# Twenty lender rank slots instead of sixteen in the expert gather of a transformer layer on eight cores

**Profiler page.** How to read it: one execution, slowest core, us unless ns; L and a number is a source line. 1 busy time by engine, 2 the same in 40 slices (tenths; PEclk the granted TensorE clock), 3 DMA queues, 4 the chain that set the end, 5 groups by cost and what they waited for, 6 DMA issues and landing times.

```text
span 372.7 us, 5455 instructions; the slowest of 8 cores (366.9 to 372.7 us)
## 1 busy us (share of the span) xinstructions
PE 278.0 (75%) x2051; PEld 171.9 (46%) x2051; DVE 216.5 (58%) x473; ACT 112.7 (30%) x284; POOL 110.3 (30%) x100
## 2 busy tenths in 40 slices
PE   2978988738879968397388566179978977667776
PEld 1565667425445755375256311033425644343434
DVE  1231459882465149936989999989982212122245
ACT  3130413302223012103044163033546433333423
POOL 1000000791001129202603643243773644342000
PEclk9996989968998999869959966765999999998999
DMA  7999999999999999999998999999999999999992
GB/s 199 320 327 337 339 348 346 343 343 339 316 330 287 311 335 342 345 336 325 310 312 281 317 315 347 334 347 358 282 343 334 339 334 340 339 345 332 320 345 99
DMA packets 18162, 119.65 MB, mean 321 GB/s; under 512 B 2954, under 2 KB 3338, under 8 KB 4062
## 3 DMA queue, kind: packets, MB, share of 16 engines
q0 software_dynamic: 9744, 61.82, 49.5%
q1 hardware_dynamic: 8208, 57.28, 45.9%
q10 hardware_dynamic: 184, 0.20, 0.3%
HBM read 126.42 MB, written 0.26 MB: 340 GB/s over the span
## 4 chain that ended last, share of the span: by engine, by line
DVE 32%; PE 28%; DMA 27%; issue 5%; ACT 3%; another core or an unknown queue 2%; SPq 1%; POOL 0%; DVEq 0%; POOLq 0%
DMA ring<-in_experts,idx 21%; DVE ring L1201 7%; DMA ring<-in_ada_mix 7%; PE ps L1408 4%; DVE found L1123 4%; PE ps L1340 4%; DVE ring L853 4%; PE ps L1396 2%; DVE extra L1201 2%; PE ps L1492 1%; PE ps L1294 1%; PE ps L1461 1%; DVE hot_p L1181 1%; PE ps L1619 1%
## 5 line engine op out<-in xcount | busy, mean ns | idle before, releaser
L604 POOL DMA_INDIRECT ring<-in_experts,idx x44 | 51.8, 1177 | 62.4 <-PE ps L1619 36.1
L1619 PE MATMUL ps<-ring,diag 128*64 128x512 f32 x148 | 44.1, 704 | 22.5 <-ACT diag L785 22.5
L1201 DVE SCALAR_TENSOR_TENSOR ring<-ring,hf_tok 128x1024 f32<-128x1024 f32 x37 | 45.3, 1224 | 23.5 <-DMA ring<-in_experts,idx 21.1
L853 DVE SCALAR_TENSOR_TENSOR ring<-ring,silu_row 128x1024 f32<-128x1024 f32 x24 | 33.8, 1455 | 0.0
L1619 PEld LDWEIGHTS ps<-ring,diag 128*64 128x64 f32 x148 | 9.8, 154 | 48.6 <-ACT diag L785 42.5
L780 ACT ACTIVATE gel<-dot 128x1 f32<-128x1 f32 x48 | 9.7, 201 | 62.8 <-DVE ring L1201 44.3
L768 ACT ACTIVATE u_t<-ps 128x1024 f32<-128x1024 f32 x16 | 16.2, 1024 | 21.7 <-PE ps L1677 21.6
L1340 PE MATMUL ps<-w_kva,x_t 128*128 128x192 f32 x96 | 20.8, 375 | 2.0 <-DVE w_kva L872 2.0
L1619 PE MATMUL ps<-extra,diag 128*64 128x512 f32 x44 | 14.9, 782 | 8.5 <-ACT diag L785 8.1
L1340 PEld LDWEIGHTS ps<-w_kva,x_t 128*128 128x128 f32 x96 | 18.7, 221 | 4.8 <-issue 3.5
L1218 DVE TENSOR_TENSOR pair_diag<-ps,lent_g 128x128 f32<-128x128 f32 x8 | 2.3, 292 | 31.8 <-PE ps L1692 24.4
(11 more groups left out here) (307 smaller groups left out, 507.9 us busy)
## 6 DMA issues: line engine op xcount, KB each, us to landing
ring<-in_ada_rows SPq DMA_DIRECT2D x12, 1024.0 KB, 26.0
ring<-in_ada_mix SPq DMA_DIRECT2D x8, 1024.0 KB, 25.4
ring<-in_w_gate SPq DMA_DIRECT2D x8, 1024.0 KB, 28.3
ring<-in_wq SPq DMA_DIRECT2D x8, 1024.0 KB, 19.1
ring<-in_w_poolx SPq DMA_DIRECT2D x4, 1024.0 KB, 14.1
ring<-in_w_out SPq DMA_DIRECT2D x4, 1024.0 KB, 10.7
x_t<-in_x_t SPq DMA_DIRECT2D x3, 1024.0 KB, 20.3
ring<-in_uqk SPq DMA_DIRECT2D x2, 1024.0 KB, 31.1
```

Source lines behind the costliest of these rows:

```text
L604: g.indirect_dma_start(out=spot(s)[:, :], out_offset=None, in_=a["experts"], in_offset=at, bounds_check=EXPERTS - 1, oob_is_err=False).the ...
L853: ins = v.scalar_tensor_tensor(out=rows[:, n, :], in0=rows[:, n, :], scalar=1.0, in1=silu_row[:, :], op0=ALU.mult, op1=ALU.mult, accum_out ...
L1201: v.scalar_tensor_tensor(out=u, in0=u, scalar=1.0, in1=hf_tok[:, :], op0=ALU.mult, op1=ALU.mult, accum_out=dot[:, s:s + 1]).then_inc(dot_r ...
L1619: ins = mm(ps[half * OWN:(half + 1) * OWN, 2, :], weights, rows[:, half * D // 2:(half + 1) * D // 2], start=(s == SUM_ORDER[0]), stop=(s ...
```

**Old kernel.**

| what | value |
|---|---|
| time, median of 3 (lowest to highest) | 374.52 us (373.19 to 375.87) |
| profiled execution, its own time | 374.45 us |
| span of the slowest core in it | 372.7 us (all cores 366.9 to 372.7) |
| busy: PE, DVE, ACT, POOL | 278.0, 216.5, 112.7, 110.3 us |
| queue q0 (software, the gathers and the last 5 pieces) | 9744 packets, 61.82 MB, 49.5% of 16 engines |
| queue q1 (hardware, the weights) | 8208 packets, 57.28 MB, 45.9% |
| HBM read over the span | 126.42 MB, 340 GB/s with what was written |
| chain that ended last | DVE 32%, PE 28%, DMA 27%, issue 5% |

**Computes.**

```python
q = (xc @ peer_wq).reshape(n_tok, PEER_HEADS, 2, PEER_HALF)
s = jnp.einsum('thpc,pnc->thpn', q, peer_keys).astype(jnp.float32)
s_top, i_top = lax.top_k(s, PEER_TOPK)
cand = s_top[..., 0, :, None] + s_top[..., 1, None, :]
cand_idx = i_top[..., 0, :, None] * N_KEYS + i_top[..., 1, None, :]
best, pos = lax.top_k(cand.reshape(n_tok, PEER_HEADS, PEER_TOPK * PEER_TOPK), PEER_TOPK)
experts = jnp.take_along_axis(cand_idx.reshape(...), pos, axis=-1)
g = jax.nn.softmax(best, axis=-1).astype(xc.dtype)
u = peer_u[experts]
v = peer_v[experts]
a = jax.nn.gelu(jnp.einsum('thkd,td->thk', u, xc), approximate=False) * g
return jnp.einsum('thk,thkd->td', a, v)
```

**Modification.** Ranks 0 to 3 of head pair 2 become lenders too. The 20 lender slots stand in pairs every three slots from index 30 (before: 16, in pairs every four from index 28). The ids of these four ranks are spread over all partitions in a second round (`spread_lent(MORE, 1, 4)`), so that the searches for head pairs 2 and 3 run over 2048 + 128 + 512 lent columns plus the asked ids, instead of 2048 plus the asked ids. The search for head pair 0 moves from behind the routing of head pair 2 into its middle. The nine ordinary slots between the lender pairs are no longer added by PE: DVE adds weight times row v into an SBUF tile, and PE adds that tile once, near the end. The one-hot tiles grow from 16 to 20 ranks. A column vector that PE spread through diagonals now comes as rows with a small input. The warming matmuls ahead of the routing go from 10 to 8. Several tiles change their place in memory.

```diff
@@ -107,35 +107,45 @@
 X_PART = [-(-(k + 1) * KEYS // CHUNK) - 1 for k in range(KC)]
 ALONE = 8
-LENDER = 1
+LENDER, MORE = 1, 2
+MORE_RANKS = 4
 LENT = TOPK * P
+ASIDE = P
+MORE_AT = LENT + ASIDE
+TAIL = MORE_AT + MORE_RANKS * P
+RANKS = TOPK + MORE_RANKS
 EXPERTS = NK * NK
 ASKS = {1: 0, 0: TOPK, 2: TOPK + 8, 3: 2 * TOPK + 8}
 NASK = 3 * TOPK + 8
-EARLY_PAIRS = 0
-PAIRS = EARLY_PAIRS + TOPK // 2
-PAIR_AT = [28 + 4 * (n // 2) + n % 2 for n in range(2 * PAIRS)]
-LEND_AT = PAIR_AT[2 * EARLY_PAIRS:]
-_own = iter([(hg, k) for hg in (0, 2, 3) for k in range(TOPK)])
-PLAN = [(LENDER, LEND_AT.index(s)) if s in LEND_AT else next(_own) for s in range(SLOTS)]
+LENT_ASK = {0: LENT, 2: TAIL, 3: TAIL + TOPK}
+LENT_W = TAIL + 2 * TOPK
+PAIRS = RANKS // 2
+PAIR_AT = [30 + 3 * (n // 2) + n % 2 for n in range(RANKS)]
+_own = iter([(hg, k) for hg in (0, 2, 3) for k in range(MORE_RANKS if hg == MORE else 0, TOPK)])
+_lent = iter([(LENDER, k) for k in range(TOPK)] + [(MORE, k) for k in range(MORE_RANKS)])
+PLAN = [next(_lent) if s in PAIR_AT else next(_own) for s in range(SLOTS)]
 IDX_MADE = [0, 2, LENDER, 3]
 GATE_MADE = [0, 2, 3]
-SUM_ORDER = []
+DOT_SLOTS = [_s for _s in range(SLOTS) if _s not in PAIR_AT]
+ADD_SLOTS = [_s for _s in DOT_SLOTS if PAIR_AT[0] < _s < PAIR_AT[-1]]
+TURNED = [_s for _s in DOT_SLOTS if _s not in ADD_SLOTS]
+FREE_ORDER = []
 for _s in range(SLOTS):
     if _s not in PAIR_AT:
-        SUM_ORDER.append(_s)
+        FREE_ORDER.append(_s)
     if _s in PAIR_AT[3::2] or _s == PAIR_AT[-1] + 2:
         _b = PAIR_AT.index(_s) // 2 - 1 if _s in PAIR_AT else PAIRS - 1
-        SUM_ORDER += PAIR_AT[2 * _b:2 * _b + 2]
-DOT_SLOTS = [_s for _s in range(SLOTS) if _s not in PAIR_AT]
-SUM_AT = [SUM_ORDER.index(_s) for _s in range(SLOTS)]
+        FREE_ORDER += PAIR_AT[2 * _b:2 * _b + 2]
+SUM_ORDER = [_s for _s in FREE_ORDER if _s not in ADD_SLOTS]
+SUM_AT = {_s: SUM_ORDER.index(_s) for _s in SUM_ORDER}
 PIECES = 5
-FINAL_ROWS, BORROW_2, ROUTE_3, FRONT_ROWS, LEND, ASK, HOT_ROWS, LATE_ROWS = 2, 3, 6, 7, 10, 11, 14, PAIR_AT[-1] + 3
+FINAL_ROWS, BORROW_2, ROUTE_3, FRONT_ROWS, LEND, ASK, HOT_ROWS, LATE_ROWS = 2, 3, 6, 7, 10, 11, 14, SLOTS - 3
 PARTS = 3
 HOT_N = 16
...
 HOT_AT = [14, 15, 18, 22]
 HOT_SUMS = [15, 18, 22, 26]
+HOT_BANKS, HOT_W = (0, 1), 8
 EXTRA = 3
 FRONT = D // 4
...
@@ -500,7 +515,11 @@
                 wait_free(eng, NCH + s - EXTRA)
             elif s >= SPOTS:
-                eng.wait_ge(v_used, s - SPOTS + 1)
+                freed = FREE_ORDER[s - SPOTS]
+                if freed in ADD_SLOTS:
+                    eng.wait_ge(add_used, ADD_SLOTS.index(freed) + 1)
+                else:
+                    eng.wait_ge(v_used, SUM_AT[freed] + 1)
         def wait_rows(eng, s):
...
@@ -587,10 +607,8 @@
                    allow_small_or_imprecise_dtypes=True).then_inc(ranges_made, 1)
-            pool.wait_ge(y_tok_ready, 1)
+            pool.wait_ge(x_mid_ready, 1)
             g.tensor_copy(silu_gate[:, :, :], silu[:, :, 0:1].to_broadcast([P, KC, OWN])).then_inc(silu_gate_ready, 1)
-            g.tensor_tensor(gcol_diag[:, :, :], ident[:, :].unsqueeze(1).to_broadcast([P, KC, P]),
-                            colv("g_ffn_post").unsqueeze(2).to_broadcast([P, KC, P]), ALU.mult).then_inc(gdiag_ready, 1)
             for s in range(SLOTS):
@@ -758,6 +776,10 @@
             copy_q(3)
             copy_scores(3)
+            act.wait_ge(ids_turned, 2)
+            f(ids_t[:, :], ps[0:2 * TOPK, 2, 0:P], ACT.Copy).then_inc(ids_t_ready, 1)
+            act.wait_ge(lent_spread, 3)
+            f(lent[:, MORE_AT:TAIL], bank(0, MORE_RANKS * P), ACT.Copy).then_inc(lent_ready, 1)
             gate_e(2)
@@ -779,10 +801,14 @@
                 step.link(f(gel[:, s:s + 1], dot[:, s:s + 1], ACT.Gelu))
                 act.wait_ge(gate_ready, GATE_MADE.index(hg) + 1)
+                if s in ADD_SLOTS:
+                    f(weight[:, s:s + 1], gel[:, s:s + 1], ACT.Copy, scale=gate[:, hg, k:k + 1]).then_inc(diag_ready, 1)
+                    return
                 step.link(f(weight[:, s:s + 1], gel[:, s:s + 1], ACT.Copy, scale=gate[:, hg, k:k + 1]))
-                if dots >= 4:
-                    act.wait_ge(v_used, SUM_AT[DOT_SLOTS[dots - 4]] + 1)
-                f(diag[dots % 4][:, :], fold[:, 0:OWN], ACT.Copy, scale=weight[:, s:s + 1]).then_inc(diag_ready, 1)
+                n = TURNED.index(s)
+                if n >= 4:
+                    act.wait_ge(v_used, SUM_AT[TURNED[n - 4]] + 1)
+                f(diag[n % 4][:, :], fold[:, 0:OWN], ACT.Copy, scale=weight[:, s:s + 1]).then_inc(diag_ready, 1)
             act.wait_ge(fold_ready, 2)
@@ -799,12 +825,12 @@
                     copy_u(PAIR_AT.index(s))
                 else:
+                    if s - 2 in PAIR_AT[::2]:
+                        lent_gelu(PAIR_AT.index(s - 2) // 2)
                     expert_weight(s)
-                    if s - 3 in PAIR_AT[::2]:
-                        lent_gelu(PAIR_AT.index(s - 3) // 2)
             f(spare[:, 2:3], col("eps"), ACT.Sqrt)
-            act.wait_ge(v_used, SLOTS)
+            act.wait_ge(v_used, len(SUM_ORDER))
             f(y_sq.rearrange("p k t -> p (k t)"), bank(2), ACT.Square, accum_out=o_ss[:, :]).then_inc(o_sq_ready, 1)
             act.wait_ge(o_sum_done, 1)
...
@@ -1044,12 +1070,15 @@
                                            in1=sel[:, 1, at], op0=ALU.mult, op1=ALU.add).then_inc(idx_ready, 1)
                     return
-                x = LENT + ASKS[hg]
-                ins = v.scalar_tensor_tensor(out=lent[:, x:x + ranks], in0=sel[:, 0, at], scalar=float(NK),
-                                             in1=sel[:, 1, at], op0=ALU.mult, op1=ALU.add)
                 if hg == LENDER:
+                    ids = lent_own[:, :]
+                else:
+                    ids = lent[:, LENT_ASK[hg]:LENT_ASK[hg] + ranks]
+                ins = v.scalar_tensor_tensor(out=ids, in0=sel[:, 0, at], scalar=float(NK), in1=sel[:, 1, at],
+                                             op0=ALU.mult, op1=ALU.add)
+                if hg in (LENDER, MORE):
                     ins.then_inc(lender_ids, 1)
-                    dve.wait_ge(lender_ids, 1)
+                    dve.wait_ge(lender_ids, 1 if hg == LENDER else 2)
                 else:
                     step.link(ins)
...
@@ -1094,6 +1123,8 @@
                     step.add(v.max_index(top_i[:, p, 8:16], top[:, p, 8:16], s_work[:, p, :]))
                 step.sync()
+                if between is not None:
+                    between()
                 cf = cand.rearrange("p x y -> p (x y)")
                 step.link(v.max(best[:, 0:8], cf))
@@ -1117,40 +1148,68 @@
             def search(hg, n):
-                dve.wait_ge(lent_ready, 2)
+                dve.wait_ge(lent_ready, 3 if hg in (2, 3) else 2)
                 x = ASKS[hg]
-                for at in range(x, x + n, 8):
-                    step.add(v.max_index(found[:, at:at + 8], lent[:, LENT + at:LENT + at + 8], lent[:, 0:LENT + at + 8]))
+                for at in range(0, n, 8):
+                    if hg == LENDER:
+                        ids, seen = lent_own[:, at:at + 8], LENT
+                    else:
+                        ids, seen = lent[:, LENT_ASK[hg] + at:LENT_ASK[hg] + at + 8], LENT_ASK[hg] + at + 8
+                    step.add(v.max_index(found[:, x + at:x + at + 8], ids, lent[:, 0:seen]))
                 step.sync()
-                return slice(x, x + n), lent[:, LENT + x:LENT + x + n]
+                return x
+
+            def skip(hg, k, x, n, ids):
+
+                cols = slice(hg * TOPK + k, hg * TOPK + k + n)
+                return v.scalar_tensor_tensor(out=idx[:, cols], in0=is_lent[:, x:x + n], scalar=float(EXPERTS), in1=ids,
+                                              op0=ALU.mult, op1=ALU.add)
+
+            def borrowed(hg, k, x, n):
+
+                at, last = slice(x, x + n), LENT if hg == 0 else TAIL
+                step.add(v.tensor_scalar(not_lent[:, at], found[:, at], float(last), None, ALU.is_ge))
+                step.link(v.tensor_scalar(is_lent[:, at], found[:, at], float(last), None, ALU.is_lt))
+                y = LENT_ASK[hg] + x - ASKS[hg]
+                skip(hg, k, x, n, lent[:, y:y + n]).then_inc(idx_ready, 1)
+
+            def repeated(hg, n, ids, at):
+
+                x = ASKS[hg]
+                dve.wait_ge(pool_made, 5)
+                step.link(v.tensor_tensor(is_lent[:, x:x + n], found[:, x:x + n], place[:, at:at + n], ALU.not_equal))
+                return skip(hg, 0, x, n, ids)
             def borrow(hg, n):
-                at, ids = search(hg, n)
-                step.add(v.tensor_scalar(not_lent[:, at], found[:, at], float(LENT), None, ALU.is_ge))
-                step.link(v.tensor_scalar(is_lent[:, at], found[:, at], float(LENT), None, ALU.is_lt))
-                cols = slice((hg + 1) * TOPK - n, (hg + 1) * TOPK)
```

(158 more changed lines are left out.)

14 lines of the change are left out of this document (8 added, 6 removed).

**Predicted.** The prediction took DMA to bound the kernel from about 270 us to the last slots, with DVE busy without a break from 200 to 270 us. It summed 374.5 - 3.4 - 1.5 + 3.2 = 372.8 us, range 368 to 378.5.

**Effect.** The kernel now needs 0.82% more time.

The change makes the kernel a little slower: 376.19 us (median of 12 runs, 374.53 to 391.41) against 373.49 us (median of 12, 370.53 to 377.56) for the kernel before on the same chip, ratio 1.0082, 95% interval 1.0051 to 1.0113. The profiled execution took 374.53 us, the fastest of its twelve, with a span of 372.8 us on its slowest core, core 4.

The account below looks back on a forecast made before the run.

Parts of the forecast that it names:

- DVE surplus: Wider searches, one-hot rows, gate sums, small operations: 4.7 us more before DVE catches up, 3.2 reaching the end at 260 us.
- this should give back about 1.5 of the 2.1 us: Head pair 0's last indices, moved from 200.3 to about 196 us, regain 1.5 us of the DMA shortfall at 200 to 210.
- the 3.4 us for the bytes: Gathers: 512 more lent rows take out about 3.9% of 3584 rows, 140 rows, 1.15 MB, 3.4 us at 333 GB/s.
- The strongest way to the other side: Second id spreading ends behind 205 us, DVE stands some 3 us, whole surplus reaches the end, early indices gain nothing: 380 us.
- PE's relief was worth nothing: Taking the nine additions from PE gains nothing, as PE is not what ends last behind 280 us.
- DMA binds behind 280 us: From about 270 us to the last slots DMA bounds the kernel: share 0.99 at 333 GB/s, DVE busy 2.8 of 10 us.

**Why the prediction was wrong.**

The forecast was 372.8 us, a gain of 0.5%, as a sum of three terms: 3.4 us of DMA time saved with the bytes, 1.5 us from making head pair 0's last indices earlier, and 3.2 us lost of a DVE surplus of 4.7 us. Measured: 376.19 us, a loss of 0.8%, 95% interval 0.5 to 1.1%.

**The main cause.** The added DVE work stands ahead of the dot products that free the gather buffers, while DMA was further on than before, and DMA ran dry: from 240 to 270 us the 16 DMA engines were idle for 5.9 us on the mean of the cores, against 0.6 us before. With nothing but 5.0 us of DVE time added to the kernel before, at the same places, it took 3.9 us longer (mean span of the cores whose granted clock was 0.87 or more, 372.6 against 368.7 us). With the whole change kept and only DVE's long stretches moved some slots later, the hole closed and the kernel was 1.0% faster than before (370.86 us, ratio 0.990, interval 0.9866 to 0.9935), while nearly the same move on the kernel before gave 0.9988 (0.9941 to 1.0035). The order of DVE's work is thus what made the change slower. That all of the gain of 1.0% is the bytes' is not shown: in the profiles 2.0 of 3.1 us stand already at the first expert indices, ahead of the gathers.

**The step that failed: "this should give back about 1.5 of the 2.1 us" for the early indices, and the 3.4 us for the bytes, both added in full to a DVE term.** The gains of DMA and the delay of DVE are not terms of one sum. Where DVE's progress ends the wait, time that DMA wins before that point makes it wait earlier and longer. With DVE late by 5.5 us and no gain of DMA, as in the kernel with DVE time alone, the 16 engines were idle for 2.6 us from 240 to 270 us; with DVE late by 5.4 us and fewer bytes and earlier indices, as in the change, for 5.9 us (both delays counted from the first expert indices).

The early indices were mis-sized as well. The 2.1 us came from one window of the slowest core, 200 to 210 us, where DMA was busy for 0.83 of the time; on the mean of the cores it was 0.96, which leaves 0.4 us. With the search for head pair 0 early and nothing else, that share rose to 0.99, the idle time from 240 to 270 us rose from 0.6 to 1.0 us, and the ratio was 1.0053 (0.9998 to 1.0107): no gain.

The bytes came out nearly as forecast, 1.21 MB a core on the mean (forecast 1.15), which is 3.6 us at 333 GB/s. Part of that is luck: it took the 512 new lent rows to spare 3.9% of 3584 rows, which does not follow from the 12.6% that 2048 lent rows spared before, since a quarter of that is 3.15%, or 0.93 MB; measured were 148 rows, 4.1%. At most 1.7 us of the 3.6 came through in the change's profile, the difference between DVE's 5.4 us of delay and the end's 3.7 us, both counted from the first indices.

**The DVE surplus**, forecast as 4.7 us of which 3.2 reach the end, was named rightly. The four wide searches took 2.96 to 2.99 us instead of 2.32 to 2.34, as forecast; the eight gate sums 0.65 us instead of 0.55, 0.8 us in all and not 1.1. The last gate sum came 5.4 us later counted from the first indices. That 3.2 us would reach the end was a guess between none and all, and the last gather was issued the full 5.4 us later. That the first indices came 3.6 us earlier in the change's profile stood in no term; counted from the start of the program its last gate sum is only 1.8 us later.

**The strongest way to the other side**, 380 us, had the right direction, the whole surplus at the end and the early indices worth nothing, tied to the wrong condition, a second spreading of ids that ends so late that DVE stands for 3 us. The spreading was not late: the first wide search began at 198.43 us, right behind the third dot product. No late spreading was needed.

**That PE's relief was worth nothing** does not hold in general on the new layout. With the nine slots between the pairs given back to PE the kernel took 391.67 to 407.39 us, though in one run the four cores at granted clocks of 0.89 to 0.91 took 369.7 to 370.8 us, no more than with the whole change. PE then waits for ACT in every group of three slots, 7.9 us a group on the cores that kept up and 9.0 to 10.7 us on the late ones, and the DMA needs about 8.3 us for the three (estimated from 58.8 MB in 64 slots at 333 GB/s). In the old layout, a pair every four slots, DMA was busy for 0.99 of the time in the pairs; the new one has no room for these additions on PE when its matmuls are slow.

**What bounds the rest.** That DMA binds behind 280 us held: it was busy for 0.98 or more of each window up to 340 us on the mean of the cores. The windows from 280 to 340 us stay between 333 and 345 GB/s on the mean of the cores. The Trainium skill, page "HBM Reference", section "Specifications (TRN2)", gives about 358 GB/s as the effective share of a core; the trace agrees to within 7%, from below.

**What to carry to other kernels.**

A saving on one resource and a cost on another add up only if the same one of them binds throughout. Here DMA binds except where DVE holds the buffers; so ask first which wait ends last in that stretch, and do not count a DMA gain ahead of it before that wait is gone. Take the size of a hole from all cores: the one on the slowest core was four times that of the mean. When a stage gets more work on the engine that frees buffers, place the freeing work (here the dot products) ahead of the long operations whose results are needed later: the same change went from 0.8% slower to 1.0% faster by that alone.
